# Halves of the peer_v rows on four column groups, and the last 48 v rows of units 0 and 5 between the u rows of units 1 and 6

## The chip, the cores and the metric

The kernel runs on one core of one Trainium2 chip. The metric is the device time of one execution in microseconds. The engines are TensorE (PE in the rows, PEld its weight loads), VectorE (DVE), ScalarE (ACT), GpSimd (POOL) and SyncE (SP), which only issues transfers. Each engine runs its own instruction stream in order and waits on semaphores for the others.

## The reference

One inference step of a two-layer backbone for 128 context tokens (group 0) and 512 latent tokens (group 1), model width 1024, all in float32. Each layer has a mixer (a gated linear recurrence scanned in both directions, and attention over 128 cached and the new keys), and then an expert retrieval, "PEER", which carries most of the traffic:

```python
s1 = jnp.einsum('thd,hkd->thk', q[:, :, 0], k1)
s2 = jnp.einsum('thd,hkd->thk', q[:, :, 1], k2)
v1, i1 = lax.top_k(s1, PEER_TOPK)
v2, i2 = lax.top_k(s2, PEER_TOPK)
...
best_s, best_pos = lax.top_k(cand_s, PEER_TOPK)
idx = jnp.take_along_axis(cand_i, best_pos, axis=-1)
gate = jax.nn.softmax(best_s, axis=-1)
ue = u[idx]
act = jax.nn.gelu(jnp.einsum('td,thkd->thk', xb, ue).astype(jnp.float32), approximate=False)
ve = v[idx]
return jnp.einsum('thk,thkd->td', (gate * act).astype(xb.dtype), ve)
```

For each token and each of 8 heads, 16 of 16,384 experts are chosen; each has a row of 1024 numbers in `peer_u` and one in `peer_v`. A tile of 128 tokens thus reads 128 u rows per token and 128 v rows per token.

## The kernel before

The work on tokens goes by tiles of 128. There are four passes, in the order context layer 0, latents layer 0, context layer 1, latents layer 1, with 1, 4, 1 and 4 tiles. The ten tiles' expert retrievals are *units* 0 to 9: units 0 and 5 are the context tile of the two layers, units 1 to 4 and 6 to 9 the latent tiles.

A function `plan()` writes out one list of steps, `PLAN`. Every engine goes through this list in the same order and issues its own share of each step, so the list sets the order on each engine. `spread(a, b, until)` merges two lists by estimated lengths; `until` presses the second list into the first part of the first one (0.85 for units 0 and 5).

A unit has these steps:

- `("topk", u, hh)`: VectorE finds the 16 experts of head hh. With it, the row numbers of that head are known, and GpSimd may gather its u rows. `("soft", u)` makes the gates and the transposed row numbers for the v rows.
- `("hp", u)`: ScalarE copies the normed row of the tile from SBUF (`h2`) into PSUM (`acc`).
- `("u", u, c)`, 64 steps of two rows: GpSimd gathers the c-th pair of u rows, one row of 1024 floats for each of the 128 partitions (tokens), into the ring; VectorE multiplies and sums each with the normed row (`dots`, line 1505).
- `("gelu", u)`: ScalarE and VectorE turn the dots into weights and place them in `wz`.
- `("v", u, c)`, 64 steps of two rows: GpSimd gathers a pair of v rows. Here one gather fetches the 128 chosen rows of one token. TensorE sums them into `acc` (`sum_v`, line 930): a weight block of 32 columns that is zero but for one column puts token `col` in one of 32 output rows of column group `col % 4`. Both halves of a row (512 columns each) use the same group.
- `("fin", u)`: the sum times a gate is added to the residual `x` (`finish`).

All gathers go through one ring of `GR = 10` row buffers, in plan order: GpSimd issues gather n when the consumer of gather n - 10 is done (line 643). The u rows' consumer is VectorE, the v rows' is TensorE. The weight tiles of the other work come on SP's queue through a ring of three.

Between these steps lies the other work: `beside_u[u]` and `beside_v[u]` are merged with the u and v steps of unit u. `hg` steps are the scans, `inp` the input projections, `ada` the modulations, `sc` and `pv` attention heads, `outp` the output projection, `wq` and `score` the expert queries. For units 0, 1 and 6 the search can't be overlapped with an earlier unit, and `chosen_and_read` mixes it with the first 96 u rows: heads 0 and 1, then six times 16 u rows and a head. The text calls this the choice stage; one such group of 16 dots and a search is a block. In units 1 and 6 it has nothing beside it. The list `ahead[1]` (attention, output projection and expert queries of the first latent tile) is run alone between unit 0 and unit 1.

Of the kernel before, what the change touches and what calls it, by code (L numbers as in the profile page):

```python
# [43 lines left out]
LEVELS = (1, 2, 4, 8, 16, 32, 64)  # L44
MERGED = 5
LV = len(LEVELS) + 2
BATCHES = [[(0, 1)], [(0, 4)], [(0, 1)], [(0, 3), (3, 4)]]


# [107 lines left out]
    return [(step, 3) for step in spread(a, b)]  # L157


def chosen_and_read(p, t, beside):  # L160

    u = U0[p] + t
    heads = choice(p, t)
    share = TOPK // CU
    out = [heads[0], heads[1]]
    for hh in range(2, H):
        out += [(("u", u, c), 2.6) for c in range((hh - 2) * share, (hh - 1) * share)] + [heads[hh]]
    return spread(out + [heads[H]], beside), [(("u", u, c), 1) for c in range((H - 2) * share, NCU)]


def plan():

    def alone(steps):
        return [step for step, _ in steps]

    out = alone(modulations(0, 0, 2 * SECT) + norms(0, 0) + projections(0, 0))
    out += spread(scans(0, 0, 1), modulations(0, 2 * SECT, 3 * SECT))
    out += spread(keys_values(0) + spread_pairs(attention(0, 0), outputs(0)), modulations(0, 3 * SECT, N_ADA))
    out += alone([(("keys", 0), 0)] + queries(0, 0))
    entry = {0: (0, 0, norms(1, 0) + projections(1, 0, 0, 20)), 1: (1, 0, []), 6: (3, 0, [])}  # L180
    ahead = {1: spread_pairs(attention(1, 0), outputs(1)) + [(("keys", 1), 0)] + queries(1, 0)}
    prompt_q = queries(2, 0)
    beside_u = {0: projections(1, 0, 20) + scans(1, 0, 1), 1: attention(1, 1) + joined(1, 1),
                2: spread_pairs(attention(1, 2) + attention(1, 3), modulations(1, N_ADA // 2, N_ADA)) + queries(1, 2),
                3: keys_values(2) + spread_pairs(attention(2, 0), outputs(2)) + [(("keys", 1), 0)] + queries(1, 3),
                4: norms(3, 0) + projections(3, 0),
                5: norms(3, 1) + projections(3, 1) + scans(3, 3, 4) + keys_values(3)[:6],
                6: attention(3, 1) + joined(3, 1), 7: attention(3, 2) + joined(3, 2), 8: attention(3, 3) + joined(3, 3)}
    beside_v = {0: scans(1, 1, 4) + keys_values(1),
                1: searched(1, 1) + spread_pairs(choice(1, 1), modulations(1, 0, N_ADA // 2)),  # L190
                2: spread_pairs(choice(1, 2), norms(2, 0) + projections(2, 0, 0, 20)) + projections(2, 0, 20)
                + scans(2, 0, 1),
                3: [(("keys", 2), 0)] + spread_pairs(choice(1, 3), prompt_q[:-1]) + prompt_q[-1:] + choice(2, 0),
                4: scans(3, 0, 3),
                5: keys_values(3)[6:] + spread_pairs(attention(3, 0), outputs(3)) + [(("keys", 3), 0)] + queries(3, 0),
                6: searched(3, 1) + choice(3, 1), 7: searched(3, 2) + choice(3, 2), 8: searched(3, 3) + choice(3, 3),
                9: [(("y", u), 3) for u in range(NU - 5, NU - 1)]}
    dense = {0: 0.85, 5: 0.85}
    for u in range(NU):
        out += alone(ahead.get(u, []))  # L200
        rest = [(("u", u, c), 1) for c in range(NCU)]
        if u in entry:
            steps, rest = chosen_and_read(*entry[u])
            out += [("hp", u)] + steps
        else:
            out.append(("hp", u))
        out += spread(rest, beside_u.get(u, []), dense.get(u, 1.0))
        out.append(("gelu", u))
        out += spread([(("v", u, c), 1) for c in range(NCV)], beside_v[u], dense.get(u, 1.0))
        out.append(("fin", u))  # L210
    return out + [("y", NU - 1)]


# [156 lines left out]
def build(nc, A, O):  # L370
    with ExitStack() as ctx:
# [283 lines left out]
        def _(pe):  # L655
# [262 lines left out]
            def sum_v(k, u, c):  # L918

                if c == 0 and u:  # L920
                    pe.wait_ge(C["xr"], u)
                if c * CV % WG == 0:
                    pe.wait_ge(C["wz"], NG * u + c * CV // WG + 1)
                cols = [c * CV + i for i in range(CV)]
                rows = [landed(pe, "peer_v", u, col) for col in cols]
                for half in range(2):
                    for col, row in zip(cols, rows):
                        q, i = col % 4, col // 4
                        at = 32 * (col % (2 * WG)) + 31 - i
                        ins = nc.tensor.matmul(acc[32 * q:32 * q + 32, half * 512:(half + 1) * 512],  # L930
                                               wz[:, at:at + 32], row[:, half * 512:(half + 1) * 512],
                                               start=(i == 0), stop=(i == 31))
                        if half == 1:
                            ins.then_inc(C["gv"], 1)
# [25 lines left out]
        def _(act):  # L960
# [15 lines left out]
            def norm(k, p, t, which):  # L976
# [15 lines left out]
                    ins.then_inc(C["te"], 1)  # L992
                if which:
                    u = U0[p] + t
                    if u >= 2:
                        act.wait_ge(C["hp"], 2 * (u - 1))
                    for i in range(2):
                        src = got_t(n + 2 + i)
                        copy(h2[:, u % 2, 512 * i:512 * (i + 1)].rearrange("p (c t) -> p c t", t=P), src)\
                            .then_inc(C["te"], 1)  # L1000
# [207 lines left out]
        def _(dve):  # L1208
# [288 lines left out]

            def dots(k, u, c):

                if c == 0:  # L1500
                    dve.wait_ge(C["hp"], 2 * (u + 1))
                for i in range(CU):
                    rows = landed(dve, "peer_u", u, c * CU + i)
                    n = c * CU + i
                    v.tensor_tensor_reduce(rows, rows, acc[:, :], 1.0, 0.0, ALU.mult, ALU.add, dot[:, n:n + 1])\  # L1505
                        .then_inc(C["gu"], 1)

            def gelu(k, u):
# [6 lines left out]
            def finish(k, u):  # L1515
                p = max(q for q in range(4) if U0[q] <= u)
                xt = x[:, PASSES[p][0] + u - U0[p], :]
                dve.wait_ge(C["gv"], H * TOPK * (u + 1))
                dve.wait_ge(C["ra"], u + 1)
                v.tensor_tensor(acc[:, 0:512], acc[:, 0:512], gate[:, :], ALU.mult).then_inc(C["rb"], 1)  # L1520
                dve.wait_ge(C["rb"], u + 1)
                v.tensor_tensor(xt[:, 0:512], xt[:, 0:512], acc[:, 0:512], ALU.add).then_inc(C["xh"], 1)
                dve.wait_ge(C["ia"], before(k, "ia") + 1)
                link(v.tensor_tensor(acc[:, 512:1024], acc[:, 512:1024], gate[:, :], ALU.mult))
                v.tensor_tensor(xt[:, 512:1024], xt[:, 512:1024], acc[:, 512:1024], ALU.add).then_inc(C["xr"], 1)
                dve.wait_ge(C["xr"], u + 1)

            def result(k, u):
# [114 lines left out]
```

## Time and profile before

| | us |
|---|---|
| median of 3 runs | 5358.82 (5356.69 to 5366.58) |
| span of the profiled execution, first to last instruction | 4907.9 |
| VectorE busy | 2860.9 (58%) |
| TensorE matmul busy | 3090.0 (63%) |
| GpSimd busy | 2439.9 (50%) |
| memory read | 1604.63 MB, mean 328 GB/s over the span |

The profile gives the span of one execution and not its whole device time; the runs' median lies 450.9 us above the span. TensorE's mean granted clock is 0.792 of 2.4 GHz. In a row, a float32 matmul counts as two records: a `v` step of four matmuls is x8. VectorE's dot is the instruction called CUSTOM_DVE_ANT_0.

### The profile page before, as it was taken

The numbers are of one execution on the slowest core, as the hardware profiler recorded it, in microseconds if no ns is written. First come the engines' busy times: TensorE is split into PE (matmuls) and PEld (weight loads), VectorE is DVE, ScalarE is ACT, GpSimd is POOL, SyncE is SP. The second block draws the span as 40 slices with busy tenths as digits, with TensorE's granted clock in tenths as the row PEclk, the third lists the DMA queues.
The fourth block names the chain that finished last, engine by engine and source line by source line (L and its number), as shares of the span: only waits on it lengthen the run. The fifth ranks groups of instructions, "written<-read, shape, count | busy, mean of one in ns | idle before, by whom it ended". The sixth has DMA issues, their size and how long they took to land. (4 is left out here: it accounts for less than half of the span.)

```text
span 4907.9 us, 51364 instructions
## 1 busy us (share of the span) xinstructions
PE 3090.0 (63%) x18926; PEld 1914.5 (39%) x18926; DVE 2860.9 (58%) x7102; ACT 608.7 (12%) x1307; POOL 2439.9 (50%) x2565
## 2 busy tenths in 40 slices
PE   6659678721787769656777863682078557558136
PEld 5555643520534554344346353351053333233001
DVE  1339772268336654687687559316934874864850
ACT  2211021200101110111011110210010110110000
POOL 0015255034355435654655754444536766766776
PEclk9679789665797589868988985896579769679679
DMA  6469578277699879999999997797769999999999
GB/s 220 146 201 358 207 260 303 70 266 276 225 413 388 324 299 417 354 401 362 409 367 391 397 385 258 278 342 295 282 202 418 400 395 416 398 401 412 409 420 371
DMA packets 447640, 1611.55 MB, mean 328 GB/s; under 512 B 55328, under 2 KB 57760, under 8 KB 445600
## 3 DMA queue, kind: packets, MB, share of 16 engines
q0 software_dynamic: 368640, 1342.34, 70.7%
q1 hardware_dynamic: 78752, 265.93, 14.6%
q8 instruction: 153, 2.51, 0.2%
q14 instruction: 95, 0.78, 0.0%
HBM read 1604.63 MB, written 3.44 MB: 328 GB/s over the span
## 5 line engine op out<-in xcount | busy, mean ns | idle before, releaser
L643 POOL DMA_INDIRECT ring<-in_peer_u,eidx x1280 | 1207.5, 943 | 1529.2 <-DVE dot L1505 768.5
L643 POOL DMA_INDIRECT ring<-in_peer_v,eidxT x1280 | 1232.1, 963 | 916.2 <-PE acc L930 529.3
L1505 DVE CUSTOM_DVE_ANT_0 ring<-ring,acc 128x1024 f32<-128x1024 f32 x1280 | 1497.2, 1216 | 135.7 <-DMA ring<-in_peer_u,eidx 115.8
L930 PE MATMUL acc<-ring,wz 128*32 128x512 f32 x5120 | 1113.8, 626 | 250.9 <-DMA ring<-in_peer_v,eidxT 238.0
L930 PEld LDWEIGHTS acc<-ring,wz 128*32 128x32 f32 x5120 | 260.6, 112 | 918.7 <-issue 860.3
L883 PE MATMUL pp<-hT,wring 128*128 128x128 f32 x2560 | 330.7, 289 | 47.0 <-DMA wring<-in_w_q 46.6
L685 PE MATMUL tb<-ident,lat 128*128 128x128 f32 (+1 forms) x412 | 101.3, 389 | 405.2 <-DVE lat L1488 390.3
L883 PEld LDWEIGHTS pp<-hT,wring 128*128 128x128 f32 x2560 | 312.6, 202 | 102.7 <-DMA wring<-in_w_q 57.3
L1446 DVE MAX8 v<-lat 128x8 f32<-128x128 f32 x160 | 47.0, 293 | 463.6 <-ACT lat L970 371.6
L727 PE MATMUL pp<-wring,hT 128*128 128x128 f32 (+1 forms) x2240 | 275.4, 286 | 33.4 <-DMA wring<-in_w_in_tail 16.7
L727 PEld LDWEIGHTS pp<-wring,hT 128*128 128x128 f32 x2240 | 269.3, 202 | 49.6 <-DMA wring<-in_w_in 19.9
L855 PE MATMUL tb<-U,lat 128*128 128x64 f32 x672 | 151.8, 402 | 210.0 <-ACT lat L970 210.0
L685 PEld LDWEIGHTS tb<-ident,lat 128*128 128x128 f32 (+1 forms) x412 | 77.1, 210 | 428.3 <-DVE lat L1488 391.7
L721 PE MATMUL pp<-hT,wring 128*128 128x128 f32 (+2 forms) x960 | 226.4, 397 | 19.1 <-DMA wring<-in_w_in 10.5
L855 PEld LDWEIGHTS tb<-U,lat 128*128 128x128 f32 x672 | 137.4, 304 | 238.5 <-ACT lat L970 238.5
L685 PE MATMUL tb<-ident,xn 128*128 128x128 f32 (+1 forms) x240 | 52.5, 391 | 265.7 <-DVE xn L1233 226.1
L879 PE MATMUL pp<-wring,hT 128*128 128x128 f32 x1280 | 171.3, 296 | 51.6 <-DMA wring<-in_w_out 45.0
L721 PEld LDWEIGHTS pp<-hT,wring 128*128 128x128 f32 x960 | 146.9, 201 | 106.9 <-issue 58.7
L879 PEld LDWEIGHTS pp<-wring,hT 128*128 128x128 f32 x1280 | 161.7, 208 | 65.8 <-DMA wring<-in_w_out 51.1
L1520 DVE TENSOR_TENSOR acc<-acc,gate 128x512 f32<-128x512 f32 x10 | 7.0, 699 | 303.9 <-ACT gate L970 303.9
L840 PE MATMUL pp<-U,hT 96*128 96x128 f32 (+1 forms) x288 | 153.9, 684 | 5.8 <-ACT hT L970 4.9
L750 PE MATMUL pp<-wqb 64*128 64x128 f32 x1120 | 97.6, 323 | 91.0 <-DVE wqb L1278 90.7
(197 smaller groups left out, 3238.5 us busy)
## 6 DMA issues: line engine op xcount, KB each, us to landing
wring<-in_w_q SPq DMA_DIRECT2D x160, 512.0 KB
wring<-in_w_in SPq DMA_DIRECT2D x125, 512.0 KB
wring<-in_w_ada SPq DMA_DIRECT2D x96, 512.0 KB
wring<-in_w_out SPq DMA_DIRECT2D x80, 512.0 KB
ring<-in_peer_u,eidx POOLq DMA_INDIRECT x1280, 6.4
ring<-in_peer_v,eidxT POOLq DMA_INDIRECT x1280, 7.2
wkvb<-in_keys SPq DMA_DIRECT2D x5, 1024.0 KB, 7.0
wqb<-in_wqb SPq DMA_DIRECT2D x4, 1152.0 KB, 11.6
```

Of the source, the lines that this page charges most:

```text
L643: pool.indirect_dma_start(ring[:, n % GR, :], None, A[table], bass.IndirectOffsetOnAxis(ap=rows, axis=0),).then_inc(s_g[n % GR], 16)
L685: ins = nc.tensor.transpose(tb[0:m, n % 2, i * P:(i + 1) * P], piece, ident[:, :])
L721: ins = nc.tensor.matmul(out[:, 0:n], wt[:, c, :], h[:, c, 0:n], start=(c == 0), stop=(c == KC - 1))
L727: ins = nc.tensor.matmul(out[:, (t - t0) * P:(t - t0) * P + m], h[:, c, (t - t0) * P:(t - t0 + 1) * P], wt[:, c, 0:m], start=(c == 0), sto ...
L750: ins = nc.tensor.matmul(out[:, e * 512 + gg * P:e * 512 + (gg + 1) * P], KX[r, m % 2, gg, :], QP[r, m % 2, gg, :], start=True, stop=True)
L840: ins = nc.tensor.matmul(b[:, k0:k0 + kn], QT[0:DQ, hh, :], kT[0:DQ, hh, k0:k0 + kn], start=True, stop=True)
L855: ins = nc.tensor.matmul(tb[:, bank, 256:256 + DK], PT[:, hi, a, :], vatt[:, a, hh * DK:(hh + 1) * DK], start=(a == 0), stop=(a == kt_n - 1))
L879: project_chunk(i, "id", lambda out, w, m, c: nc.tensor.matmul(out, m, w, start=(c == 0), stop=(c == KC - 1)))
L883: project_chunk(i, "ia", lambda out, w, m, c: nc.tensor.matmul(out, w, m, start=(c == 0), stop=(c == KC - 1)))
L930: ins = nc.tensor.matmul(acc[32 * q:32 * q + 32, half * 512:(half + 1) * 512], wz[:, at:at + 32], row[:, half * 512:(half + 1) * 512], sta ...
L1446: link(v.max(vals[:, 0:8], src))
L1505: v.tensor_tensor_reduce(rows, rows, acc[:, :], 1.0, 0.0, ALU.mult, ALU.add, dot[:, n:n + 1])\
```

## The change

Four things change.

- In `sum_v` the second half of each v row goes to column group `(col + 2) % 4` instead of `col % 4`. A step's four matmuls then lie on four groups. The second half of the sum stands 64 partitions off its tokens, and `finish` adds it to the residual in two instructions of 64 partitions.
- `LATE = {0: 24, 5: 24}`: the last 24 v steps (48 rows) of units 0 and 5 leave their unit's v stage and are mixed evenly into the choice stage of units 1 and 6 (`read_late`): 8 v rows to each 16 u rows. The residual step of units 0 and 5 follows after that.
- As `acc` is still in use then, the dots of units 1 and 6 read the normed row from `h2` in SBUF. The `hp` step falls away for them, and the norm that fills the same half of `h2` two units later waits for their dots.
- `ahead[1]` is no longer run alone but merged into unit 0's v stage, behind the work that was there.

```diff
--- before.py
+++ after.py
@@ -44,6 +44,7 @@
 LEVELS = (1, 2, 4, 8, 16, 32, 64)
 MERGED = 5
 LV = len(LEVELS) + 2
+LATE = {0: 24, 5: 24}
 BATCHES = [[(0, 1)], [(0, 4)], [(0, 1)], [(0, 3), (3, 4)]]
 
 
@@ -157,14 +158,20 @@
     return [(step, 3) for step in spread(a, b)]
 
 
-def chosen_and_read(p, t, beside):
+def read_late(reads, late):
+
+    return [(step, 2.6 if step[0] == "u" else 0) for step in spread([(r, 1) for r in reads], [(r, 1) for r in late])]
+
+
+def chosen_and_read(p, t, beside, late):
 
     u = U0[p] + t
     heads = choice(p, t)
     share = TOPK // CU
     out = [heads[0], heads[1]]
     for hh in range(2, H):
-        out += [(("u", u, c), 2.6) for c in range((hh - 2) * share, (hh - 1) * share)] + [heads[hh]]
+        out += read_late([("u", u, c) for c in range((hh - 2) * share, (hh - 1) * share)],
+                         late[(hh - 2) * len(late) // (H - 2):(hh - 1) * len(late) // (H - 2)]) + [heads[hh]]
     return spread(out + [heads[H]], beside), [(("u", u, c), 1) for c in range((H - 2) * share, NCU)]
 
 
@@ -197,17 +204,21 @@
                 9: [(("y", u), 3) for u in range(NU - 5, NU - 1)]}
     dense = {0: 0.85, 5: 0.85}
     for u in range(NU):
-        out += alone(ahead.get(u, []))
         rest = [(("u", u, c), 1) for c in range(NCU)]
+        if u - 1 not in LATE:
+            out.append(("hp", u))
         if u in entry:
-            steps, rest = chosen_and_read(*entry[u])
-            out += [("hp", u)] + steps
-        else:
-            out.append(("hp", u))
+            late = [("v", u - 1, c) for c in range(NCV - LATE.get(u - 1, 0), NCV)]
+            steps, rest = chosen_and_read(*entry[u], late)
+            out += steps
+        if u - 1 in LATE:
+            out.append(("fin", u - 1))
         out += spread(rest, beside_u.get(u, []), dense.get(u, 1.0))
         out.append(("gelu", u))
-        out += spread([(("v", u, c), 1) for c in range(NCV)], beside_v[u], dense.get(u, 1.0))
-        out.append(("fin", u))
+        out += spread([(("v", u, c), 1) for c in range(NCV - LATE.get(u, 0))], beside_v[u] + ahead.get(u + 1, []),
+                      dense.get(u, 1.0))
+        if u not in LATE:
+            out.append(("fin", u))
     return out + [("y", NU - 1)]
 
 
@@ -925,7 +936,7 @@
                 rows = [landed(pe, "peer_v", u, col) for col in cols]
                 for half in range(2):
                     for col, row in zip(cols, rows):
-                        q, i = col % 4, col // 4
+                        q, i = (col + 2 * half) % 4, col // 4
                         at = 32 * (col % (2 * WG)) + 31 - i
                         ins = nc.tensor.matmul(acc[32 * q:32 * q + 32, half * 512:(half + 1) * 512],
                                                wz[:, at:at + 32], row[:, half * 512:(half + 1) * 512],
@@ -992,8 +1003,10 @@
                     ins.then_inc(C["te"], 1)
                 if which:
                     u = U0[p] + t
-                    if u >= 2:
-                        act.wait_ge(C["hp"], 2 * (u - 1))
+                    if u - 3 in LATE:
+                        act.wait_ge(C["gu"], H * TOPK * (u - 1))
+                    elif u >= 2:
+                        act.wait_ge(C["hp"], after(("hp", u - 2), "hp"))
                     for i in range(2):
                         src = got_t(n + 2 + i)
                         copy(h2[:, u % 2, 512 * i:512 * (i + 1)].rearrange("p (c t) -> p c t", t=P), src)\
@@ -1497,12 +1510,16 @@
 
             def dots(k, u, c):
 
-                if c == 0:
-                    dve.wait_ge(C["hp"], 2 * (u + 1))
+                normed = h2[:, u % 2, :] if u - 1 in LATE else acc[:, :]
+                if c == 0 and u - 1 in LATE:
+                    p = max(q for q in range(4) if U0[q] <= u)
+                    dve.wait_ge(C["te"], after(("norm", p, u - U0[p], 1), "te"))
+                elif c == 0:
+                    dve.wait_ge(C["hp"], after(("hp", u), "hp"))
                 for i in range(CU):
                     rows = landed(dve, "peer_u", u, c * CU + i)
                     n = c * CU + i
-                    v.tensor_tensor_reduce(rows, rows, acc[:, :], 1.0, 0.0, ALU.mult, ALU.add, dot[:, n:n + 1])\
+                    v.tensor_tensor_reduce(rows, rows, normed, 1.0, 0.0, ALU.mult, ALU.add, dot[:, n:n + 1])\
                         .then_inc(C["gu"], 1)
 
             def gelu(k, u):
@@ -1522,7 +1539,10 @@
                 v.tensor_tensor(xt[:, 0:512], xt[:, 0:512], acc[:, 0:512], ALU.add).then_inc(C["xh"], 1)
                 dve.wait_ge(C["ia"], before(k, "ia") + 1)
                 link(v.tensor_tensor(acc[:, 512:1024], acc[:, 512:1024], gate[:, :], ALU.mult))
-                v.tensor_tensor(xt[:, 512:1024], xt[:, 512:1024], acc[:, 512:1024], ALU.add).then_inc(C["xr"], 1)
+                for lo, at in ((0, 64), (64, 0)):
+                    to = xt[lo:lo + 64, 512:1024]
+                    ins = v.tensor_tensor(to, to, acc[at:at + 64, 512:1024], ALU.add)
+                ins.then_inc(C["xr"], 1)
                 dve.wait_ge(C["xr"], u + 1)
 
             def result(k, u):
```

## Rows read from the trace of the kernel before

**Rows 1.** Stages: start:end, length, busy us (instructions) by engine, clock, DMA, GB/s

```profile
841.00:865.00 24.00, 18.36 (x89) 4.58 (x88) 0.00 (x0) 0.60 (x1) 11.65 (x13) 1.00 0.89 344
865.00:1028.00 163.00, 112.23 (x646) 94.44 (x644) 44.22 (x123) 38.02 (x69) 0.22 (x1) 0.73 0.29 94
1037.00:1195.00 158.00, 0.00 (x0) 0.00 (x0) 154.53 (x379) 0.00 (x0) 90.57 (x97) 0.50 0.84 318
1318.00:1530.00 212.00, 174.95 (x1237) 82.72 (x1238) 77.03 (x328) 14.00 (x40) 118.75 (x126) 0.93 0.99 397
1816.00:2029.00 213.00, 181.88 (x1139) 90.22 (x1140) 110.63 (x374) 26.74 (x66) 122.01 (x126) 0.94 0.91 359
2245.00:2454.00 209.00, 164.58 (x969) 80.48 (x965) 145.97 (x592) 14.83 (x28) 118.00 (x124) 0.94 0.96 379
2669.00:2842.00 173.00, 153.65 (x1112) 63.99 (x1108) 92.59 (x162) 25.69 (x51) 125.12 (x126) 0.98 0.98 382
4024.00:4206.00 182.00, 147.91 (x803) 62.17 (x803) 73.34 (x302) 7.27 (x14) 117.42 (x124) 0.98 1.01 404
4212.00:4385.00 173.00, 74.95 (x328) 59.84 (x328) 163.86 (x306) 22.09 (x51) 119.60 (x127) 0.59 1.01 405
4732.00:4896.00 164.00, 122.84 (x513) 29.81 (x511) 9.68 (x17) 3.01 (x11) 114.78 (x121) 0.99 1.00 411
```

**Rows 2.** Timeline, unit 1's choice and unit 5's end: start, length, instruction [idle before]

```profile
1065.03 1.22 DVE L1505 CUSTOM_DVE_ANT_0 ring<-ring,acc 128x1024 f32<-128x1024 f32 x1
...
1092.91 1.22 DVE L1505 CUSTOM_DVE_ANT_0 ring<-ring,acc 128x1024 f32<-128x1024 f32 x1
...
1094.41 0.94 POOL L643 DMA_INDIRECT ring<-in_peer_u,eidx  x1 [8.31 <-DVE dot L1505]
...
3358.53 0.69 DVE L1525 TENSOR_TENSOR x<-x,acc 128x512 f32<-128x512 f32 x1
```

**Rows 3.** Stretches, TensorE's line 930 alone: busy us, clock, DMA share, GB/s

```profile
767.00:841.00 74.00, 23.76 (x136) 6.30 (x136) 0.88 0.75 270
3096.00:3325.00 229.00, 75.95 (x424) 16.99 (x416) 0.92 0.83 307
```

**Rows 4.** Timeline of TensorE in the v stages of units 0 and 5

```profile
665.65 1.16 PE L750 MATMUL pp<-wqb 64*128 64x128 f32 x16 [1.25 <-DVE wqb L1278]
...
827.11 5.34 PE L930 MATMUL acc<-ring,wz 128*32 128x512 f32 x40
...
3275.43 1.94 PE L930 MATMUL acc<-ring,wz 128*32 128x512 f32 x16
...
3297.68 1.91 PE L930 MATMUL acc<-ring,wz 128*32 128x512 f32 x8
...
3353.64 2.05 PE L698 MATMUL pp<-ident,mods 128*128 128x128 f32 x16
```

**Rows 5.** Groups by line in 1037 to 1195: count, busy us, mean ns, idle before, releasers

```profile
L1505 DVE CUSTOM_DVE_ANT_0 ring<-ring,acc 128x1024 f32<-128x1024 f32 x96 | 110.1, 1215 | 0.2
L643 POOL DMA_INDIRECT ring<-in_peer_u,eidx x97 | 91.1, 939 | 67.7 <-DVE dot L1505 47.3 <-issue 20.4
```

**Rows 6.** The page: its first line, and the u gathers' median us to landing

```profile
span 4907.9 us, 51364 instructions
...
ring<-in_peer_u,eidx POOLq DMA_INDIRECT x1280, 6.4
```

**Rows 7.** Timeline, gathers beside VectorE's work with two SBUF inputs

```profile
1417.09 0.76 DVE L1473 TENSOR_TENSOR cand<-abf,iota 128x256 f32<-128x256 f32 x2
...
1417.14 1.18 POOL L643 DMA_INDIRECT ring<-in_peer_v,eidxT  x1 [0.30 <-PE acc L930]
...
2469.55 0.93 POOL L643 DMA_INDIRECT ring<-in_peer_u,eidx  x1 [0.30 <-issue]
...
2470.13 1.22 DVE L1221 CUSTOM_DVE_ANT_0 xn<-x 128x1024 f32<-128x1024 f32 x1
2470.78 1.38 POOL L643 DMA_INDIRECT ring<-in_peer_u,eidx  x1 [0.30 <-issue]
```

## The prediction

> **What bounds the kernel now.** I read the stages first, then the block of one choice stage, the v matmuls, and single gathers beside VectorE's work [rows 1]. From unit 1's sum stage on, the gather of expert rows fills the memory system: 0.99 of the DMA time at 397 GB/s in 1318 to 1530 us, and 411 GB/s where nothing else competes, in 4732 to 4896. One row of 128 x 1024 floats is 0.524 MB, so 411 GB/s is 1.28 us a row. GpSimd issues a gather every 1.24 us (0.94 of work and 0.30 between), and 96 dots take VectorE 110.1 us, 1.147 each [rows 2, 5, 7]. These three paces are nearly equal, so a change gains only where the DMA has slack: around the boundaries from unit 0 to 1 and from unit 5 to 6, which the change rebuilds. In unit 1's choice stage, 1037 to 1195 us (unit 6's is built alike), VectorE works 154.5 of 158 us, TensorE does nothing, GpSimd 90.6 us, and the DMA moves 318 GB/s. Before each lies a chain on TensorE and VectorE with v rows in it, and a tail of v rows alone (841 to 865, and its like before unit 6) in which VectorE has 0.0 us of work [rows 1].
>
> **Part 1, v rows out of the sum stage.** Now 128 rows (64 steps) are spread so that 85% of them, 54 steps, lie beside the other work and the rest follows alone. After the change 80 rows remain: 34 steps beside the work, 6 behind it. The 6 are mostly in the ring already and VectorE doesn't wait for them, since the residual step has moved; the 24 us tail therefore leaves the path to the first top-k search: -24 at each boundary.
>
> Within the chain before unit 6, the v matmuls take 76.0 us of 3096 to 3325 [rows 3]. A single step (8 matmul records) takes 1.91 us, two neighbouring ones together 1.94, and five that had landed 5.34, 1.07 each [rows 4]: neighbours already use all four column groups. After, 34 steps of 1.07 make 36 us. Of the 40 us saved some was hidden behind ScalarE and weight loads; bounds 0 and -40, I take -28.
>
> Before unit 1 the scans gain nothing: TensorE waits 1.25 us for VectorE at each level beside a v step [rows 4]. In 767 to 841 the v steps take 23.8 us [rows 3]; about 6 remain (12 of 68 rows by the planner's weights, 54 of 304), 6.4 us: -17. The 16 steps that now lie in the attention and queries of sample tile 0, which ran alone from 865, add at most 17 us; I take +8, as TensorE there is busy 112 of 163 us, at a clock share of 0.73 [rows 1], and so has room. The loads that move with them (keys of 1 MB, 24 weight tiles) keep their order on SP's queue, and with 32 rows they need some 58 x 1.28 = 74 us of memory time in about 158. Sum: -33 before unit 1, -52 before unit 6.
>
> **Part 2, 48 v rows into the choice stage.** A block of it is one top-k search and 16 dots. Blocks start 27.88 us apart (1065.03 to 1092.91 [rows 2]): 18.35 of dots, 9.53 of search. GpSimd waits 8.31 us in a block for a ring slot that VectorE has not freed [rows 2], 47.3 us in the stage [rows 5]. With 24 rows a block, GpSimd alone would need 24 x 1.243 = 29.8 us. But the ring holds 10 rows, in the order uu vv uuuu vv. Worked through from the end of a search: VectorE has 6 landed u rows, done at 6.9 us; GpSimd gets its first slot at 1.25; a row lands 6.4 us after its issue [rows 6]; the last u row of the block is issued at 17.4, lands at 23.8, its dot ends at 25.0, and the next search at 34.5. GpSimd stalls again for 4.6 us as the ring is full. So 34.5 us without any new conflict.
>
> There is one. The dots of units 1 and 6 now read the normed row from SBUF (h2) instead of PSUM (acc), so both inputs lie in SBUF. The trace has the same instruction with two SBUF inputs at line 1221. A gather issued at 2470.78 us, inside it, took 1.38 us instead of 0.94: it ended 0.81 us after that instruction had [rows 7]. Beside the dots from PSUM it takes 0.939 on average [rows 5]. Two short instructions of this kind back to back at line 1473 (0.76 together, 0.42 each with the overlap) stretch a gather to 1.18 us, which is 0.81 us after the end of the first, so it gets in between [rows 7]. Thus a gather that starts in a dot waits for that dot's end, and then needs 0.81 + 0.30 us to the next start: nearly a dot's length, so that it catches every dot's end or every second one. All later gathers, the v rows' too, stand behind a held one in the same queue.
>
> With that, worked through as above: in the first 6.9 us three gathers come through (at 2.3, 3.5 and 5.7 us) instead of five; u rows land at 8.6, 9.8, 12.0, 13.3; each later dot holds one more gather by up to 1.1 us; the last u row is issued at 21.8, lands at 28.2, its dot ends at 29.4, the search at 39. The load, 24 x 0.524 MB in 39 us, is 323 GB/s and fits. Six blocks, less the last search, plus 1.5 for a ring not yet full at the start: 6 x 39 - 9.5 + 1.5 = 226 us instead of 5 x 27.88 + 18.4 = 157.8 between the same two points, first dot to 96th. +68 at each boundary. Bounds: 34.5 a block (+40) and twice a dot's length for each held gather, 41 (+80); I take the one from the line 1221 rows, because it is the same instruction.
>
> By the Trainium skill (SBUF — State Buffer, "Who interferes with whom") a VectorE instruction with two SBUF inputs shares a port with a GpSimd instruction that reads SBUF, and whichever is first keeps it for its whole instruction. The trace agrees in one direction only: the line 1221 instruction at 2470.13 started inside a gather and still lasted 1.22 us [rows 7]. If VectorE were held too, each of the 16 dots would stand behind a gather, which is the third rival below.
>
> **Part 3, the residual step** moves behind the choice; its gate matmuls, 2.05 us at full clock [rows 4], stand in front of the attention on TensorE, which idled before: twice that at the lower clock, +4 at each boundary. Dropping the copy into acc for units 1 and 6 and the wait of the later norm on the dots cost nothing: the dots waited for are over long before. Line 1525, 0.69 us [rows 2], becomes two instructions of the same width, 0.7 us more in ten units; gathers ahead in the ring hide it mostly: +3, bounds 0 and +7.
>
> **Part 4, column groups elsewhere.** A single step should go from 1.91 to about 1.07 us. In the sum stages of units 1, 2, 3 and 4 and 6 to 8 this can give at most what the DMA leaves under 411 GB/s: 212 x (1 - 397/411) = 7, 27, 16, 12 and about 4 each for three stages like 4024 to 4206, together 75 us [rows 1]; at least 0. I take -25: unit 4 waits on its scans, unit 1 and 6 to 8 move 397 to 404 GB/s already. A less busy TensorE also gets a lower clock: 0.59 in 4212 to 4385 with 75 us busy of 173 [rows 1].
>
> **Sum.** Before unit 1: -33 + 68 + 4 = +39. Before unit 6: -52 + 68 + 4 = +20. Elsewhere -25 + 3 = -22. Together +37 us on the profiled 4907.9 [rows 6], 4945. The runs' median, 5358.8, is 450.9 us above the span (what lies around the profiled instructions); I carry that over: 5396 us. I name a difference of 0.2%, 10.7 us, as the least that runs of this kernel can tell.
>
> **Rivals.**
> - *The gathers are not held* (or the 10 slots cover it): blocks of 34.5 us, 2 x (27 + 1.5) less: 5339. For it: scans with many short two-input instructions in 2669 to 2842 still let GpSimd issue 126 gathers in 125 us of work, 0.99 each [rows 1]. Against it: those are short, a dot is long. The two boundaries break even at 35.1 us a block with part 4 left in; below that the kernel is faster. 0.2.
> - *TensorE was the bound* in the sum stages: part 4 gives its 75 and the chain before unit 6 its 40: 62 less, 5334. For it: TensorE is busy 182 of 213 us in 1816 to 2029, GpSimd's ring full behind it. Against it: the bytes. 0.12.
> - *VectorE is held by the gathers as well*: each dot behind a gather's 0.94 us, blocks of 16 x 2.09 + 8 x 1.24 + 9.5 = 53 us, 2 x 84 more: 5564. The row at 2470.13 speaks against it. 0.03.
> - *The groups give nothing outside the choice*, because two v rows rarely land before TensorE is free or the clock falls: 25 more and some 10 of the chain's 28 lost: 5431. 0.1.
> - The forecast: 0.55.
>
> The likeliest case itself reaches from 5365 to 5425 by its bounds. For 8 in 10 the range must take in the first two rivals' middle and the last: 5333 to 5436. Faster: 0.16 of the first rival, 0.1 of the second, 0.02 of the forecast, 0.28. Same: 0.04, 0.02 and 0.08, 0.14. Slower: the rest, 0.58.
>
> **What will show it.** Blocks of units 1 and 6: starts of the dots 39 us apart (34.5: first rival). Mean gather in these stages above 1.2 us instead of 0.939. The first search of unit 6 some 50 us after the chain's start earlier than now, of unit 1 some 33 us. Single v steps of 1.07 us at full clock, GB/s above 375 in unit 2's and 3's sum stages. If the stage of choice is under 195 us, part 2 was wrong; if units 1 to 4 are shorter by over 50 us, part 4.

## Result and profile after

The changed kernel takes 5425.91 us (median of 4 runs, 5416.27 to 5440.93) against 5357.75 (4 runs, 5354.89 to 5366.58): ratio 1.0127, 95% interval 1.0108 to 1.0146, some 68 us slower. The forecast was 5396 us, slower; the range, 5333 to 5436, held the time.

The execution of before whose rows stand ahead of the prediction was unusually quick, stage by stage. A second profile of the same kernel (below "the second profile of before") spans 5300.5 us in an execution of 5303.19, and every later profile lies 2 to 3 us under its execution's time too. So the 450.9 us do not lie around the span, and stages of the changed kernel are compared with the second profile. It comes from a chip on which before takes 5319.2 us at the median, so whole spans do not compare. Single stages compare with care: the chain before a choice stage (the stretches are told with the rows below) takes 390 to 399 us before unit 1 and 283 to 291 before unit 6 in three profiles in which it is the same.

The first line of the page of the changed kernel:

```profile
span 5413.8 us, 51368 instructions
```

Stages of the changed kernel: the chain from unit 0's first v sum to unit 1's first dot, unit 1's choice stage (to the 96th dot), its rest (to the last dot), its sum stage (first v sum to last); the sum stages of units 2 and 3; then chain and choice stage before and in unit 6 (columns as in [rows 1]):

```profile
688.00:1056.00 368.00, 261.79 (x1755) 177.11 (x1747) 146.28 (x321) 74.37 (x136) 76.98 (x78) 0.77 0.47 154
1056.00:1286.00 230.00, 46.45 (x192) 5.55 (x192) 159.28 (x376) 1.52 (x2) 168.10 (x142) 0.50 0.89 321
1286.00:1407.00 121.00, 77.25 (x349) 61.36 (x349) 67.85 (x165) 20.75 (x48) 45.74 (x37) 0.66 0.59 201
1415.00:1626.00 211.00, 146.06 (x1234) 74.75 (x1226) 76.59 (x328) 13.44 (x37) 118.38 (x126) 0.83 1.00 402
...
1936.00:2152.00 216.00, 159.13 (x1137) 86.56 (x1129) 109.83 (x371) 25.88 (x64) 121.96 (x127) 0.84 0.92 358
2415.00:2643.00 228.00, 153.04 (x969) 74.80 (x969) 145.80 (x594) 14.99 (x30) 117.37 (x123) 0.75 0.90 340
...
3430.00:3673.00 243.00, 185.70 (x1059) 107.62 (x1059) 49.96 (x152) 53.13 (x98) 75.88 (x80) 0.83 0.67 234
3673.00:3906.00 233.00, 46.45 (x192) 5.55 (x192) 160.28 (x380) 1.52 (x2) 166.72 (x142) 0.50 0.88 319
```

The same stages in the second profile of before:

```profile
677.00:1072.00 395.00, 289.09 (x1995) 176.00 (x1995) 149.77 (x328) 78.14 (x143) 124.94 (x126) 0.86 0.59 208
1072.00:1234.00 162.00, 0.00 (x0) 0.00 (x0) 154.21 (x378) 0.00 (x0) 90.35 (x97) 0.50 0.82 312
1234.00:1345.00 111.00, 72.00 (x333) 56.39 (x333) 63.94 (x158) 19.30 (x45) 31.63 (x34) 0.68 0.61 207
1353.00:1569.00 216.00, 168.89 (x1236) 81.01 (x1233) 76.81 (x328) 13.56 (x37) 119.02 (x127) 0.91 1.00 400
...
1872.00:2094.00 222.00, 183.82 (x1137) 92.33 (x1137) 110.34 (x374) 26.77 (x66) 120.57 (x126) 0.91 0.91 353
2354.00:2575.00 221.00, 162.93 (x969) 80.00 (x969) 143.03 (x582) 15.09 (x31) 117.20 (x123) 0.93 0.91 350
...
3351.00:3641.00 290.00, 221.96 (x1267) 119.51 (x1267) 52.80 (x157) 57.07 (x104) 120.90 (x128) 0.88 0.76 283
3641.00:3804.00 163.00, 0.00 (x0) 0.00 (x0) 154.70 (x381) 0.00 (x0) 90.70 (x97) 0.50 0.82 309
```

The chains shrink (395 to 368, 290 to 243) and the choice stages grow by more (162 to 230, 163 to 233), while VectorE's work in a choice stage stays near 155 to 160 us: what is added there is waiting. Here is what it waits for, by groups of lines in unit 1's choice stage of the changed kernel (columns as in [rows 5]):

```profile
L654 POOL DMA_INDIRECT ring<-in_peer_u,eidx x96 | 115.8, 1206 | 48.2 <-issue 27.4 <-DVE dot L1522 20.4 <-PE acc L941 0.3
L1522 DVE CUSTOM_DVE_ANT_0 ring<-ring,h 128x1024 f32<-128x1024 f32 x96 | 114.9, 1224 | 66.6 <-DMA ring<-in_peer_u,eidx 65.7 <-issue 0.3
L654 POOL DMA_INDIRECT ring<-in_peer_v,eidxT x46 | 53.9, 1172 | 14.0 <-issue 13.4 <-PE acc L941 0.6
L941 PE MATMUL acc<-ring,wz 128*32 128x512 f32 x192 | 46.4, 1057 | 191.2 <-DMA ring<-in_peer_v,eidxT 191.2
```

In [rows 5] the dots waited 0.2 us in all; now they wait 65.7 us for u rows to land. The mean gather went from 939 to 1206 ns, the dot only from 1215 to 1224. The timeline at the head of a block shows how (in place of each "..." stand the dots' accumulator records and further dots):

```profile
1096.85 1.22 DVE L1522 CUSTOM_DVE_ANT_0 ring<-ring,h 128x1024 f32<-128x1024 f32 x1
...
1098.01 1.22 DVE L1522 CUSTOM_DVE_ANT_0 ring<-ring,h 128x1024 f32<-128x1024 f32 x1
1098.36 1.68 POOL L654 DMA_INDIRECT ring<-in_peer_u,eidx  x1 [4.81 <-DVE dot L1522]
...
1100.30 1.22 DVE L1522 CUSTOM_DVE_ANT_0 ring<-ring,h 128x1024 f32<-128x1024 f32 x1
1100.34 1.98 POOL L654 DMA_INDIRECT ring<-in_peer_u,eidx  x1 [0.30 <-issue]
...
1136.83 1.22 DVE L1522 CUSTOM_DVE_ANT_0 ring<-ring,h 128x1024 f32<-128x1024 f32 x1
```

The gather of 1098.36 ends at 1100.04, that is 0.81 us after the dot it started in (1098.01 + 1.22 = 1099.23); the one of 1100.34 ends at 1102.32, 0.80 after its dot (1101.52). It is the 0.81 of [rows 7]. The next block's first dot starts at 1136.83, 39.98 us after this one's; in [rows 2] the distance was 27.88.

### The profile page after: what moved, and what is told of

Read it like the earlier page. It is cut to its first block and busy times, and to the rows that moved or that the text cites. A ratio compares the mean times of both kernels' runs of the same rounds, so it can differ in the third digit from the quotient of the medians.

```text
span 5413.8 us, 51368 instructions
## 1 busy us (share of the span) xinstructions
PE 3038.7 (56%) x18926; PEld 1897.3 (35%) x18926; DVE 2867.5 (53%) x7112; ACT 606.4 (11%) x1303; POOL 2526.1 (47%) x2565
## 5 line engine op out<-in xcount | busy, mean ns | idle before, releaser
L654 POOL DMA_INDIRECT ring<-in_peer_u,eidx x1280 | 1273.9, 995 | 1463.9 <-DVE dot L1522 783.3
L941 PE MATMUL acc<-ring,wz 128*32 128x512 f32 x5120 | 920.2, 807 | 772.1 <-DMA ring<-in_peer_v,eidxT 694.4
L1522 DVE CUSTOM_DVE_ANT_0 ring<-ring,acc 128x1024 f32<-128x1024 f32 x1024 | 1191.4, 1217 | 67.3 <-issue 45.9
L941 PEld LDWEIGHTS acc<-ring,wz 128*32 128x32 f32 x5120 | 140.5, 125 | 1335.2 <-issue 1313.5
L894 PE MATMUL pp<-hT,wring 128*128 128x128 f32 x2560 | 354.2, 298 | 113.9 <-DMA wring<-in_w_q 59.1
L894 PEld LDWEIGHTS pp<-hT,wring 128*128 128x128 f32 x2560 | 331.6, 210 | 177.2 <-issue 104.2
L1522 DVE CUSTOM_DVE_ANT_0 ring<-ring,h 128x1024 f32<-128x1024 f32 x256 | 305.4, 1223 | 139.2 <-DMA ring<-in_peer_u,eidx 129.6
L732 PE MATMUL pp<-hT,wring 128*128 128x128 f32 (+2 forms) x960 | 246.8, 421 | 152.1 <-issue 120.4
L732 PEld LDWEIGHTS pp<-hT,wring 128*128 128x128 f32 x960 | 157.6, 215 | 250.4 <-issue 216.9
L761 PE MATMUL pp<-wqb 64*128 64x128 f32 x1120 | 120.3, 365 | 130.3 <-DVE wqb L1291 111.6
L761 PEld LDWEIGHTS pp<-wqb 64*128 64x128 f32 x1120 | 101.4, 259 | 178.8 <-issue 177.7
```

What stands on the lines that cost most here:

```text
L654: pool.indirect_dma_start(ring[:, n % GR, :], None, A[table], bass.IndirectOffsetOnAxis(ap=rows, axis=0),).then_inc(s_g[n % GR], 16)
L732: ins = nc.tensor.matmul(out[:, 0:n], wt[:, c, :], h[:, c, 0:n], start=(c == 0), stop=(c == KC - 1))
L761: ins = nc.tensor.matmul(out[:, e * 512 + gg * P:e * 512 + (gg + 1) * P], KX[r, m % 2, gg, :], QP[r, m % 2, gg, :], start=True, stop=True)
L894: project_chunk(i, "ia", lambda out, w, m, c: nc.tensor.matmul(out, w, m, start=(c == 0), stop=(c == KC - 1)))
L1522: v.tensor_tensor_reduce(rows, rows, normed, 1.0, 0.0, ALU.mult, ALU.add, dot[:, n:n + 1])\
```

## The experiments

All stretches in this table are us, read from the timelines' dots and v matmuls: from a unit's first v sum to the next unit's first dot (chain), from that to the end of the 96th dot (choice), and from there to the last (rest). Each cell gives the value at unit 1, then at unit 6. Each ratio is to runs of before on the same chip; b0, late, groups and sbufdots ran on one chip, psumdots, half, halfpsum and sixpsum on a second, zeropsum, six and sixplain on a third. Stretches come from one profile each: where two kernels do not differ in a stretch, it still varies by 5 to 9 us.

| kernel | ratio to before, 95% | chain | choice | rest |
|---|---|---|---|---|
| before, the profile in front | | 390, 283 | 158, 158 | 116, 117 |
| b0, before profiled again | (5303.19 us, one run) | 395, 290 | 162, 163 | 111, 113 |
| the change | 1.0127 [1.0108, 1.0146] | 368, 243 | 230, 232 | 121, 119 |
| late: without column groups | 1.0189 [1.0144, 1.0235] | 371, 256 | 229, 230 | 117, 118 |
| groups: column groups alone | 0.9977 [0.9956, 0.9998] | 391, 281 | 163, 163 | 116, 117 |
| sbufdots: dots from SBUF alone | 1.0014 [0.9994, 1.0034] | 399, 291 | 167, 164 | 114, 114 |
| psumdots: change, dots from PSUM | 1.0098 [1.0066, 1.0131] | 365, 248 | 221, 221 | 122, 124 |
| half: change, 24 late rows | 1.0013 [0.9997, 1.0030] | 370, 250 | 202, 199 | 118, 119 |
| halfpsum: 24 late rows, PSUM | 0.9971 [0.9952, 0.9991] | 369, 250 | 188, 191 | 123, 125 |
| sixpsum: 12 late rows, PSUM | 0.9914 [0.9886, 0.9942] | 366, 253 | 170, 173 | 120, 123 |
| zeropsum: no late rows, PSUM | 0.9926 [0.9899, 0.9952] | 379, 267 | 166, 168 | 119, 120 |
| six: 12 late rows, SBUF | 0.9982 [0.9970, 0.9994] | 367, 257 | 183, 189 | 122, 120 |
| sixplain: sixpsum without groups | 0.9966 [0.9949, 0.9982] | 382, 261 | 169, 173 | 121, 120 |

**b0: before once more, unchanged.**

> The kernel before, unchanged, profiled again. The first profile of it has a span of 4907.9 us while its runs take 5357; the changed kernel's profile has a span of 5413.8 for a run of 5416.3, and unit 0's u stage, which the change does not touch, takes 327 us in it instead of 292. If the first profile was of an execution with a quicker supply of rows or instructions, this one has a span near 5355 and some 327 us for that stage, and the two traces compare stage by stage. If the change itself slows untouched stages, this one has again about 4908 and 292.

It spans 5300.5 us, and unit 0's u stage takes 321 us (319 to 327 in all later profiles): the first profile was of a quicker execution, and the change does not slow that stage. VectorE's searches in its choice stages take 9.5 us as in the first profile, but for the first of each, which has 4.5 and 4.9 us of gaps.

**late: the change without the column groups** (line 939 and the split residual add as before):

```diff
-                        q, i = (col + 2 * half) % 4, col // 4
+                        q, i = col % 4, col // 4
```

> The change without the column groups: v rows late, dots of units 1 and 6 from SBUF, ahead list merged. Theory of the prediction: blocks of 39 to 40 us as in the changed kernel, and about 25 to 40 us slower than it (5450 to 5465), since the chain and the sum stages lose the groups' gain. Rival (the groups cost time by a lower TensorE clock): faster than the changed kernel, 5400 or less.

The theory's numbers came: blocks of 38.7 to 41.4 us, and 1.0189 of before, which is 5459 us where the changed kernel takes 5426. The choice stages, 229 and 230 us, are those of the changed kernel, so the column groups have no part in what these lost.

**groups: the column groups and the split add alone**, on before.

> The kernel before with the column groups and the split residual step only. Theory: 22 us faster than before (bounds 75 faster, 7 slower): 5335. Rival (nothing gained because the clock falls with TensorE's load): within 0.2% or slower, with the granted clock of the sum stages under 0.8.

The groups alone gain 0.23% (some 12 us, interval 0.02% to 0.44%), between the theory and the rival, and the change without them is 1.89% slower instead of 1.27%: they are worth some 0.6% in it, by two chips whose intervals just touch. They do nearly halve a step at either clock. Timelines of TensorE, first of late's choice stage, at a mean granted clock of 0.53 in the 8 us around the row:

```profile
1105.57 3.63 PE L941 MATMUL acc<-ring,wz 128*32 128x512 f32 x8 [10.37 <-DMA ring<-in_peer_v,eidxT]
```

then of the changed kernel, in its choice stage at 0.50 and in unit 1's sum stage, at 1.00 around the row:

```profile
1098.81 1.94 PE L941 MATMUL acc<-ring,wz 128*32 128x512 f32 x8 [6.37 <-DMA ring<-in_peer_v,eidxT]
...
1442.99 1.06 PE L941 MATMUL acc<-ring,wz 128*32 128x512 f32 x8 [1.22 <-DMA ring<-in_peer_v,eidxT]
```

3.63 became 1.94, and the 1.91 of [rows 4] became 1.06. But where TensorE worked less, its granted clock was lower: the mean over the whole execution is 0.706 with the groups alone and 0.698 in the change, 0.771 in b0 and 0.772 in late. Unit 1's sum stage, at 400 to 402 GB/s and 1.00 of the DMA time, goes from 216 to 211 us, though TensorE works 146.06 us there instead of 168.89, at 0.83 instead of 0.91. The sum stages of units 2 and 3 show another limit. They move 353 and 350 GB/s before and 358 and 340 after, so the DMA has room, and TensorE works 25 and 10 us less; yet they go from 222 to 216 us and from 221 to 228. GpSimd waits there for ring slots that a v matmul has yet to free, 96 and 101 us in b0 and 94 and 112 after (v gathers alone), so it is not the v matmuls' own length that holds the slots.

Over all profiles the sum stages gain a little. Added up over units 1 to 4 and 6 to 8, first v sum to last, they take 1410 to 1435 us in the eight profiles with the groups and 1432 to 1450 in the four later ones without: on average 22 us less (on the third chip of the table 1427 and 1435 against 1450).

**sbufdots: before, with the dots of units 1 and 6 read from SBUF** (the norm's wait for these dots, which belongs to it, is not printed):

```diff
-                    v.tensor_tensor_reduce(rows, rows, acc[:, :], 1.0, 0.0, ALU.mult, ALU.add, dot[:, n:n + 1])\
+                    normed = h2[:, u % 2, :] if u in (1, 6) else acc[:, :]
+                    v.tensor_tensor_reduce(rows, rows, normed, 1.0, 0.0, ALU.mult, ALU.add, dot[:, n:n + 1])\
```

> The kernel before, with only the dots of units 1 and 6 reading the normed row from SBUF. Theory (a gather that starts in a dot with two SBUF inputs waits for its end, VectorE is not held): mean gather in their choice stages 1.3 to 1.5 us instead of 0.94, blocks still 27.9 to 28.5 us, because 16 gathers of that pace fit in a block, and the time within 0.2% of before. Rival 1 (VectorE is held as well): blocks of 36 us or more, 80 us slower. Rival 2 (no hold): gathers of 0.94 us.

Groups by line in its choice stage of unit 1:

```profile
L643 POOL DMA_INDIRECT ring<-in_peer_u,eidx x92 | 129.0, 1402 | 38.6 <-issue 27.9 <-DVE dot L1508 10.7
L1508 DVE CUSTOM_DVE_ANT_0 ring<-ring,h 128x1024 f32<-128x1024 f32 x96 | 111.7, 1223 | 7.9 <-DMA ring<-in_peer_u,eidx 7.5
```

The gathers are held (1402 ns, 939 in [rows 5]), the dots are not, and with 16 rows a block the ring covers most of it: GpSimd's wait for a slot shrinks from 47.3 to 10.7 us, and the stage grows by 5 over b0's (2 in unit 6) and by 9 over that of the first profile. Gathers and time came as the theory said; the blocks, 28.2 to 30.8 us, are a little longer. The 0.14% is not clear of zero.

**psumdots: the change, with the first 96 dots of units 1 and 6 from an idle PSUM pair**, into which ScalarE copies the normed row. Of the edit only the dots' new operand is printed, not the new copy step `hq` and the waits for it:

```diff
+                if u - 1 in LATE and c < (H - 2) * TOPK // CU:
+                    normed = pp[:, (before(PLACE["hq", u], "it") + 1) % 2, :]
```

> The change, with the first 96 dots of units 1 and 6 reading the normed row from an idle PSUM buffer instead of SBUF. Theory (of the choice stage's 68 us some 41 come from the ring of ten slots, and 27 from gathers held by dots with two SBUF inputs): gathers of 0.94 us, blocks of 34.5 to 36 us instead of 39.6, choice stages of 198 to 206 us instead of 230, and 50 to 60 us faster than the changed kernel, 1.002 of before. Rival (the ring alone sets the block, held gathers are covered): blocks of 38 us or more, and the time of the changed kernel.

Groups by line in 1056 to 1286:

```profile
L659 POOL DMA_INDIRECT ring<-in_peer_u,eidx x99 | 92.8, 938 | 74.9 <-DVE dot L1541 44.5 <-issue 28.9 <-remote 1.2
```

The gathers are free again, and in unit 1's second to sixth block the 16 dots end 24.8 to 25.8 us after the block's start, where the prediction's working without a hold gave 25.0. But the block is 38.8 to 39.0 us long all the same, for the search after them takes 12.7 to 14.2 us instead of 9.5. Two rows of the timeline of VectorE in one search:

```profile
1123.17 0.43 DVE L1475 MAX8 bs<-cand 128x8 f32<-128x256 f32 x1 [2.29 <-remote]
...
1125.99 0.43 DVE L1478 MAX8 bs<-cand 128x8 f32<-128x256 f32 x1 [1.22 <-DVE cand L1477]
```

VectorE stands still for 2.29 us, and later for 1.22 us after its own preceding instruction, in the midst of instructions that in all but three of the changed kernel's ten searches follow one another without a gap. So without the hold a choice stage is 9 and 11 us shorter, not the 28 of the first rival. The theory had the gathers right and the block wrong. In time the two kernels are 1.0098 and 1.0127 of before, and the intervals overlap.

**half and halfpsum: 24 late rows instead of 48**, the one with dots from SBUF, the other from PSUM.

```diff
-LATE = {0: 24, 5: 24}
+LATE = {0: 12, 5: 12}
```

> The change with 24 late rows instead of 48, dots from SBUF: a block has 20 gathers. Theory: blocks of 33 to 34 us, choice stages of 190 to 196 us, the chain before them 5 to 10 us longer than with 48; 50 to 60 us faster than the changed kernel, 1.002 of before. Rival (any mix of v rows with the dots costs the same stall in each block): blocks of 38 us or more.

> 24 late rows, the first 96 dots from PSUM. Theory: blocks of 29 to 31 us, choice stages of 168 to 178 us; the tail of v rows still leaves the path, so that both boundaries together come out 20 to 35 us better than before, and with the groups 0.990 to 0.996 of before. Rival (the tail and the chain give nothing that lasts): at or above before.

Half the late rows take 29 to 33 us off a choice stage, and the kernel is 1.1% faster than the change. Half came at the ratio that its theory gave (1.0013), with choice stages of 202 and 199 us a little above it. The PSUM copy takes another 9 to 14 off them, 0.4% of the whole on the same chip, although halfpsum's searches have 0.9 to 7.8 us of gaps and half's none. Halfpsum missed its forecast: its choice stages, 188 and 191 us, lie above 178, and its 0.9971 above 0.996.

**sixpsum: 12 late rows, PSUM**, that is psumdots with

```diff
-LATE = {0: 24, 5: 24}
+LATE = {0: 6, 5: 6}
```

> 12 late rows, the first 96 dots from PSUM: 18 gathers to a block. Theory: VectorE sets the block again, 27.9 to 29 us, choice stages of 162 to 168 us; the chain is longer than with 24 late rows by 5 to 10 us at a boundary, so that the time is that of 24 late rows or a little less, 0.989 to 0.996 of before. Rival (late rows are what gains): slower than with 24.

It is faster than before and than the change; the ratio is the one expected, while the choice stages, 170 and 173 us, are a little above the expected 168. Its two chains and choices by stage, unit 1's first:

```profile
686.00:1052.00 366.00, 272.75 (x1899) 169.71 (x1899) 146.47 (x321) 76.81 (x140) 111.12 (x113) 0.82 0.59 206
1052.00:1222.00 170.00, 11.61 (x48) 1.39 (x48) 155.08 (x379) 0.00 (x0) 100.29 (x108) 0.50 0.85 328
...
3338.00:3591.00 253.00, 198.85 (x1203) 109.44 (x1203) 50.19 (x152) 55.63 (x102) 106.88 (x113) 0.86 0.80 296
3591.00:3765.00 174.00, 11.81 (x52) 1.39 (x48) 155.80 (x381) 0.00 (x0) 102.10 (x109) 0.50 0.85 324
```

The chains are as short as with 48 late rows but for 5 to 10 us before unit 6 (psumdots 248, the change 243). This led to the next.

**zeropsum: sixpsum without any late row**: what is left is the order, the PSUM copy and the groups.

```diff
-LATE = {0: 6, 5: 6}
+LATE = {0: 0, 5: 0}
```

> No v row is left for the choice stage; what stays of the change is the order (the residual step of units 0 and 5 after the choice stage, the steps ahead of units 1 and 6 spread among the v sums, the dots of units 1 and 6 from the PSUM copy) and the column groups. Theory: with 12 late rows the stretch from the first v sum to the next unit's first dot shortened as much as with 48, so the saving is from the order and not from the rows; that stretch stays at 365 to 372 us (unit 1) and 250 to 258 us (unit 6) against 395 and 290 before, the choice stage goes back to 160 to 166 us, and the ratio is 0.986 to 0.991. Rival, the rows read late carry the saving: the stretches go back to 385 to 395 and 280 to 290 us, and the ratio is 0.996 to 1.000.

Neither theory's numbers came: the chains, 379 and 267, lie between. The new order and the groups without late rows take 16 and 23 us off them (the groups alone 4 and 8), 12 late rows 13 and 13 more, the other 36 rows -2 and 10. In time the late rows are not shown to pay at all: 0.9926 without and 0.9914 with 12 of them have overlapping intervals, and the 26 us of chain are met by some 15 us in choice and rest. Which part of the order brings the 16 and 23 us, the merged list or the residual step behind the choice stage, was not separated.

**six and sixplain: which part of sixpsum pays.** Six is the change with `LATE` of 6 steps and the dots from SBUF; sixplain is sixpsum with the edit of late:

```diff
-                for lo, at in ((0, 64), (64, 0)):
-                    to = xt[lo:lo + 64, 512:1024]
-                    ins = v.tensor_tensor(to, to, acc[at:at + 64, 512:1024], ALU.add)
-                ins.then_inc(C["xr"], 1)
+                v.tensor_tensor(xt[:, 512:1024], xt[:, 512:1024], acc[:, 512:1024], ALU.add).then_inc(C["xr"], 1)
```

> 12 late rows, and the dots of units 1 and 6 read their row from SBUF instead of the PSUM copy. If gathers that wait for such dots cost as in the kernel with only that edit (blocks of 28.8 to 30.8 us) and the late rows about 0.5 us a block, the choice stages are 172 to 178 us, and the ratio is 0.991 to 0.995. Rival, the idle gaps of VectorE's searches come with gathers that are not held, and cost as much as the waiting gathers do: the choice stages are not longer than with the PSUM copy (170 and 173 us), and the ratio is 0.989 to 0.991.

> 12 late rows and the PSUM copy without the column groups. If the groups are worth here what they were alone, 0.23%, the ratio is 0.993 to 0.995, and TensorE's granted clock is near the 0.77 of before. If they are worth what they are in the whole change (0.6 to 0.9%), 0.996 to 1.000. If they are worth nothing here, 0.990 to 0.992.

Both forecasts of six missed: its choice stages of 183 and 189 us are longer than expected by either, 13 and 16 above sixpsum's, and the copy into PSUM is worth 0.7%. Sixplain falls into the second case: the groups are worth 0.5% beside a merged chain, and 0.23% alone, with intervals too wide to call these two different. Its chains are 16 and 8 us longer than sixpsum's, at a clock of 0.87 and 0.90 against 0.82 and 0.86.

## Why the prediction was right, and where its sizes were off

The direction and the largest term were right. The sum was +37 us and the kernel lost 68, which is at the upper end of what the prediction gave its likeliest case (5425 us; measured 5425.91). By its own steps, measured against b0:

- **Part 2** forecast 226 us from the first dot to the 96th, +68 at each boundary. Measured: 230 and 232 (and 162, 163 in b0), +68 and +70, from blocks of 38.7 to 41.6 us against 39. The prediction's own base was 157.8; b0's first search has a gap of 4.5 and 4.9 us that the first profile has not, so by that base the growth is 73 and 75. The means, 1206 and 1172 ns a gather, 1195 together, are at the 1.2 named beforehand. That the gather is held and the dot is not, as [rows 7] showed it, holds in the change and in sbufdots: dots of 1224 and 1223 ns beside gathers of 1206 and 1402. In unit 1's choice stage of the change 65 of the 96 dots start while a gather runs, and none takes over 1.24 us. By the Trainium skill (SBUF — State Buffer, "Who interferes with whom") either side waits for the other, whichever comes second; no run here shows a dot that waits.
- **The first rival** was priced wrongly. Its 25.0 us to the last dot of a block appeared in psumdots (24.8 to 25.8), but not its search of 9.5. Its break-even, given as 35.1 us a block, comes out of the prediction's own terms as 35.9. Nearly every search has idle gaps in psumdots, halfpsum, sixpsum and sixplain, where late rows come and dots from PSUM let the gathers run; at most three of ten in the change, late, half and six, where dots hold them; and only the first of each stage in zeropsum, groups and b0, which have no late rows. Every one of these gaps stands in front of an instruction that waits for the semaphore set by VectorE's own preceding instruction (`link` in the kernel). That they come together is seen; what delays them is not shown.
- **Part 1** forecast -33 and -52; measured -27 and -47, so it was too large by 6 and 5. The working was only half right: the 24 us of tail do not hang on 48 late rows. Zeropsum has none and has 16 and 23 of the saving (its groups included), and 12 rows bring nearly all the rest. The prediction moved 48 rows and priced the move as a whole, so it never asked what the last 36 bring: nothing before unit 1 and 5 to 10 us before unit 6, while they cost 60 us of each choice stage (170 to 230 and 173 to 232, the hold's share included; 43 to 51 us where both kernels read the dots from the same memory).
- **Part 3** forecast +4 at each boundary; the stretch behind the 96th dot grew by 10 and 7 over b0. But that stretch is 111 to 117 us in the four profiles that have no residual step in it (116 and 117 in the first profile), so that 4 to 5 us of the growth may be b0's own, and +4 is not refuted.
- **Part 4** forecast -25, or -22 with the split add. What is left of the 68 us outside the boundaries is 68 - (68 - 27 + 10) - (70 - 47 + 7) = -13 (an estimate, as the two profiles are of two chips); the groups alone gain 12, and the sum stages of all profiles are 22 us shorter with them. The size was thus near, but not by the way told: the sign named beforehand, over 375 GB/s in the sum stages of units 2 and 3, did not come (358 and 340), and these two, from which 43 of the 75 us of room were read, gave 6 and -7. The granted clock went from 0.77 to 0.70; the warning of it stood in the text and had no term in the sum.
- **The 450.9 us** carried over as lying around the span do not exist as such (2.7 us do); since a difference was forecast on top of the median, this did not move the number. But part 4's room was read from stages faster than usual: the 411 GB/s of unit 9's sum stage are 362 to 372 in all later profiles.

By these numbers the 31 us between sum and measurement are 11 in part 1, 2 in part 2, 9 in part 3 and 9 in part 4, all in the same direction. No single step explains them, and each is hardly more than what stretches vary by between two profiles.

## What to carry to other kernels

Before work is moved into a stage that has idle engines, ask for the marginal unit: here the new order without any moved row gained 0.7%, 12 moved rows gained 0.9%, which is not clearly more, and 48 lost 1.3%. The account of why is the prediction's: a ring of ten buffers serves both streams in order, and each v row put ahead delays a u row that VectorE waits for. The runs fit it, for with dots from PSUM the 16 dots of a block after the first take 18.3 us with 12 late rows, 20.0 to 22.3 with 24 and 24.8 to 25.9 with 48. The length of the ring was not varied, though, and the DMA was busy 0.88 to 0.89 of the time in these stages of the change, so its share is argued and not shown.

An operand that moves from PSUM to SBUF can cost nothing on its own engine and still slow the engine beside it; look at the other engine's mean duration (939 to 1402 ns) and at whether its queue has slack to hide that. A faster matmul shortens a stage only as far as the matmul set its pace: with TensorE 23 us less busy, unit 1's sum stage at 1.00 of the DMA time gained 5 us, and the granted clock was lower.

## What the hardware showed unexpectedly

- A gather that starts inside a dot with two SBUF inputs ends 0.80 to 0.92 us after that dot and no sooner, most of them 0.81: so do 79 of the 81 that start inside a dot in unit 1's choice stage of the change. The other two started where two dots overlap and came 0.82 us after the end of the first. The dot beside it keeps its 1.22 us.
- VectorE's searches can stand still for up to 7.8 us in all (halfpsum; 3.3 to 4.8 in each of psumdots), each time in front of an instruction that waits for VectorE's own preceding one, which by the records had ended. The cause stays open.
- The same kernel's stages differ widely between two executions where nothing in the records explains it. Unit 4's u stage, first in the profile that stands in front, then in b0:

```profile
2466.00:2667.00 201.00, 149.76 (x888) 122.05 (x888) 164.74 (x280) 27.15 (x58) 120.01 (x127) 0.83 0.99 392
```

```profile
2591.00:2875.00 284.00, 161.86 (x888) 124.81 (x888) 161.49 (x279) 27.26 (x58) 118.98 (x127) 0.75 0.75 281
```

The work is nearly the same, 161 to 165 us of VectorE and 119 to 120 of GpSimd; the 83 us more are waiting, with the DMA busy 0.75 of the time instead of 0.99. This stage takes 282 to 286 us in all twelve later profiles, on every chip, so that the first profile is the odd one. No experiment here tried to settle why.
